# One DMA for four batches in the state copies of a two-layer decoder step

## Chip, cores and metric

One core of one Trainium2 chip. The metric is the device time of one execution in microseconds, the median of three runs: 3177.38 us (3150.85 to 3177.47).

## What is computed

The reference is one inference step of a two-layer decoder for a prompt of 512 tokens and 8 sample sequences of 8 tokens each. Layer 0 mixes a sparse attention (A) and a dilated one (B), layer 1 is a three-branch sparse attention (C); each is followed by a ConvFFN. Beside the activations the step returns the states moved on by 8 rows. Of these, two matter here:

```python
kv_b = jnp.concatenate([state_kv, jnp.stack([kb, vb], 2)], 1)
return mix, ..., kv_b[:, -B_BUF:]          # B_BUF = 2048 rows of 1024 floats, 8 batches
win = jnp.concatenate([state_win, kv[:, :, 4:]], 1)
return ..., win[:, -C_BUF:]                # C_BUF = 512 rows of 256 floats, 8 batches

def conv_ffn(x, prev, w_up, conv_w, conv_b, w_down):
    ext = jnp.concatenate([prev, x @ w_up], 1)
    c = conv_b + conv_w[0] * ext[:, :n] + ...
    gate, val = jnp.split(c, 2, axis=-1)
    return (jax.nn.gelu(gate) * val) @ w_down, ext[:, n:]
```

So rows 8 to 2047 of each batch's old B state become rows 0 to 2039 of the new one, and likewise 504 rows of the C window. Nothing is computed on them.

## The kernel before

The kernel runs as a row of phases with a barrier after each. The two ConvFFN phases (`ffn_phase`, names `ffn0` and `ffn1`) take their input from SBUF (`keep.xh`, `keep.xl`: the high and the low part of each float32 value) and stream their weights from HBM.

The up-projection is a loop of 11 steps. A step makes four blocks of 128 hidden columns: two slots `s`, each with a gate and a value block. For each slot:

- SP loads `w[:, s]` in two DMAs of 512 KB (line 1637), as soon as VectorE has made the low part of what was there (`w_low`). A piece of it is 128 floats, 512 bytes.
- ScalarE makes the high part `wh` (`split_high`, line 1757), VectorE the low part `wl` (`split_low`, line 208). Both exist once for each slot, and the loads of a slot run about one step ahead of the matmuls.
- TensorE multiplies the block, three products for each of 8 slices of the 1024 inputs (`split_product`, line 216), with 24 x 2 matmuls a block.
- ScalarE and VectorE evacuate it (1777, 1840, 1841), and do the convolution and the GELU.

ScalarE's step is written out in this order: first `state_copy.step`, then for slot 0 two evacuations, `split_high` for the next step, the convolution and the GELU, then the same for slot 1. So each copy is issued behind the GELU of the step before, and everything of a step of ScalarE stands behind its copy's issue, though not behind the copy itself.

`StateCopy` spreads the copying over the steps. Each phase has half of the batches, 4 of 8. `step` issues 185 rows of 4 KB for each of its batches, straight from HBM to HBM, on ScalarE's DMA queue (line 1561). After the loop `rest` issues for each batch the last 5 rows (1568) and the whole C window, 504 rows of 1 KB (1569). The down-projection follows: 22 loads of 512 KB (1646), their high and low parts, matmuls (1729 to 1731), and two small stores of the convolution's tail in 11 of its turns, 2 rows and 16 rows of 512 floats (1807, 1808), also on ScalarE's queue. At the end of ScalarE's program `state_copy.wait` waits until all copies have landed: each DMA adds 16 to `copied`.

ScalarE's queue is called q10 in the trace, SP's q1. Both feed the same 16 DMA engines.

Of the kernel before, what the change touches and what calls it, by code (L numbers as in the profile page):

```python
# [26 lines left out]
NB, NS = 8, 8  # L27
# [5 lines left out]
PAST = 2048  # L33
# [10 lines left out]
C_WIN = 512  # L44
# [6 lines left out]
NF = D_FF // P  # L51
# [21 lines left out]
class Phase:  # L73


    def __init__(self, nc, ctx, name):
        self.nc, self.ctx, self.name, self.sems = nc, ctx, name, []
        self.body = ExitStack()
# [1233 lines left out]
class Norm:  # L1312
# [67 lines left out]
    def wait(self, e, t):  # L1380

        e.wait_ge(self.normed_left, t + 1)
        e.wait_ge(self.normed_right, t + 1)
# [162 lines left out]
class StateCopy:  # L1546
# [1 line left out]


    ROWS = (PAST - NS) // (NF // 2)  # L1550
    COUNT = 16 * (NB // 2) * (NF // 2 + 2)

    def __init__(self, io, half, copied):
        self.src_b, self.dst_b, self.src_c, self.dst_c = io["state_b_kv"], io["o_s_b_kv"], io["state_c_kv"], io["o_s_c_win"]
        self.batches, self.copied = range(half * NB // 2, (half + 1) * NB // 2), copied
        self.before = half * self.COUNT

    def step(self, e, i):

        for b in self.batches:  # L1560
            e.dma_start(self.dst_b[b, bass.ds(i * self.ROWS, self.ROWS), :],
                        self.src_b[b, bass.ds(i * self.ROWS + NS, self.ROWS), :]).then_inc(self.copied, 16)

    def rest(self, e):

        done = self.ROWS * (NF // 2)
        for b in self.batches:
            e.dma_start(self.dst_b[b, done:PAST - NS, :], self.src_b[b, NS + done:PAST, :]).then_inc(self.copied, 16)  # L1568
            e.dma_start(self.dst_c[b, 0:C_WIN - NS, :], self.src_c[b, NS:C_WIN, :]).then_inc(self.copied, 16)  # L1569

    def wait(self, e):

        e.wait_ge(self.copied, self.before + self.COUNT)


def ffn_phase(nc, name, w_up, conv_w, conv_b, w_down, prev, g, b, p_tail, s_tail, y, state_copy, keep):
# [13 lines left out]
    with phase(nc, name) as p:  # L1590
# [173 lines left out]
        def _(act):  # L1764
# [24 lines left out]
            with act.Fori(0, LOOPS - 1) as i:  # L1789
                step(i, True)  # L1790
            step(LOOPS - 1, False)
            state_copy.rest(act)
            act.wait_ge(hid_done, 4 + 2 * NF)
# [29 lines left out]
        def _(dve):  # L1823
# [42 lines left out]
            with dve.Fori(0, LOOPS - 1) as i:  # L1866
                step(i, True)
# [867 lines left out]
```

## Time and profile before

| | |
|---|---|
| median of three runs | 3177.38 us |
| profiled execution | 3177.38 us, span 3175.6 us |
| granted TensorE clock, mean | 0.848 of full |
| TensorE matmul busy | 2628.4 us, 83% |
| VectorE, ScalarE, GpSimd busy | 47%, 28%, 4% |
| first ConvFFN | about 1155 to 1640 us |
| second ConvFFN | about 2681 to 3169 us |
| bytes moved on ScalarE's queue | 83.75 MB, 6.9% of the 16 DMA engines' span |

Busy times are of one execution under the profiler. A packet in the DMA views is one piece that one engine moves; packets under 512 bytes count among those under 2 KB and under 8 KB as well. The share of a queue is the time that its packets took, as a share of 16 engines over the window; packets overlap at their ends, and a packet is counted where it starts, so in a short window the sum can pass 100%.

### The profile page before, as it was taken

The numbers are of one execution on the slowest core, as the hardware profiler recorded it, in microseconds if no ns is written. First come the engines' busy times: TensorE is split into PE (matmuls) and PEld (weight loads), VectorE is DVE, ScalarE is ACT, GpSimd is POOL, SyncE is SP. The second block draws the span as 40 slices with busy tenths as digits, with TensorE's granted clock in tenths as the row PEclk, the third lists the DMA queues.
The fourth block names the chain that finished last, engine by engine and source line by source line (L and its number), as shares of the span: only waits on it lengthen the run. The fifth ranks groups of instructions, "written<-read, shape, count | busy, mean of one in ns | idle before, by whom it ended". The sixth has DMA issues, their size and how long they took to land. (4 is left out here: it accounts for less than half of the span.)

```text
span 3175.6 us, 38646 instructions
## 1 busy us (share of the span) xinstructions
PE 2628.4 (83%) x13802; PEld 2005.9 (63%) x13802; DVE 1479.0 (47%) x2970; ACT 885.1 (28%) x1465; POOL 140.4 (4%) x404
## 2 busy tenths in 40 slices
PE   5996588868699869998969669995777776999896
PEld 1992333335455669997859555553556555999785
DVE  2224467745543545554442135763444444455444
ACT  1111111112122324443332023442332322444332
POOL 0000000000000011110010000000000001111001
PEclk9997588878655879999979657997888877999998
DMA  3444453232200236554213411205122211656521
GB/s 81 131 160 136 139 192 133 100 122 107 73 28 25 69 99 204 196 194 141 76 40 101 103 45 41 75 8 154 60 120 97 83 67 45 196 197 203 177 78 43
DMA packets 210583, 344.27 MB, mean 108 GB/s; under 512 B 34542, under 2 KB 146334, under 8 KB 206474
## 3 DMA queue, kind: packets, MB, share of 16 engines
q1 hardware_dynamic: 194992, 204.40, 21.3%
q10 hardware_dynamic: 12012, 83.75, 6.9%
q0 software_dynamic: 3456, 54.53, 4.5%
q8 instruction: 71, 1.16, 0.2%
q14 instruction: 52, 0.43, 0.0%
HBM read 315.74 MB, written 97.35 MB: 130 GB/s over the span
## 5 line engine op out<-in xcount | busy, mean ns | idle before, releaser
L216 PE MATMUL ffn_acc<-x_h,ffn_wh 128*128 128x288 f32 x1408 | 302.9, 297 | 6.0 <-DVE ffn_wl L208 6.0
L216 PE MATMUL ffn_acc<-x_l,ffn_wh 128*128 128x288 f32 x1408 | 302.6, 297 | 0.0
L216 PE MATMUL ffn_acc<-x_h,ffn_wl 128*128 128x288 f32 x1408 | 302.5, 297 | 0.0
L216 PEld LDWEIGHTS ffn_acc<-x_h,ffn_wh 128*128 128x128 f32 x1408 | 228.1, 190 | 6.2 <-issue 6.2
L216 PEld LDWEIGHTS ffn_acc<-x_h,ffn_wl 128*128 128x128 f32 x1408 | 227.9, 189 | 0.0
L216 PEld LDWEIGHTS ffn_acc<-x_l,ffn_wh 128*128 128x128 f32 x1408 | 227.8, 189 | 0.0
L1729 PE MATMUL ffn_acc<-ffn_wh,x_h 128*128 128x512 f32 x440 | 175.3, 399 | 23.8 <-DVE ffn_wl L208 23.8
L208 DVE TENSOR_TENSOR ffn_wl<-ffn_w,ffn_wh 128x2048 fp32r<-128x2048 f32 (+1 forms) x88 | 154.5, 1756 | 72.8 <-ACT ffn_wh L1757 72.8
L1730 PE MATMUL ffn_acc<-ffn_wl,x_h 128*128 128x512 f32 x440 | 173.3, 394 | 0.0
L1731 PE MATMUL ffn_acc<-ffn_wh,x_l 128*128 128x512 f32 x440 | 173.0, 393 | 0.0
L208 DVE TENSOR_TENSOR x_l<-ffn_hid,x_h 128x1152 fp32r<-128x1152 f32 x44 | 59.7, 1357 | 170.4 <-ACT x_h L1797 170.4
L560 PE MATMUL pc_logit<-pc_kT,pc_q 64*128 64x128 f32 (+3 forms) x256 | 112.8, 525 | 14.2 <-DMA pc_q<-hT_c 14.2
L620 ACT ACTIVATE pc_probs<-pc_shifted,pc_nmax 128x128 f32<-128x128 f32 (+3 forms) x128 | 71.9, 562 | 157.8 <-DVE pc_nmax L639 157.8
L1840 DVE COPY ffn_ext<-ffn_acc 128x224 f32<-128x224 f32 x88 | 34.1, 388 | 175.1 <-PE ffn_acc L216 175.1
L639 DVE CUSTOM_DVE_ANT_0 pc_shifted<-pc_logit,pc_table 128x128 f32<-128x128 f32 (+3 forms) x128 | 62.6, 489 | 109.3 <-PE pc_logit L560 109.0
L1729 PEld LDWEIGHTS ffn_acc<-ffn_wh,x_h 128*128 128x128 f32 x440 | 83.8, 191 | 41.5 <-issue 24.2
L2199 PE MATMUL sc_tps<-ident,sc_kv 128*128 128x128 f32 x384 | 67.0, 326 | 51.5 <-DMA sc_kv<-cache_c_kv,chunk_row 25.3
L588 PE MATMUL pc_out<-pc_pT,tok_c 128*64 128x128 f32 x640 | 105.3, 299 | 0.0
L1797 ACT CAST x_h<-ffn_hid 128x1152 fp32r<-128x1152 f32 x44 | 50.9, 1156 | 192.0 <-PE ffn_acc L1731 183.2
L560 PE MATMUL pab_logit<-pab_kT,pab_q 64*128 64x128 f32 (+3 forms) x128 | 84.5, 762 | 20.1 <-DMA pab_q<-hT_ab 20.1
L1201 PE MATMUL sb_outp<-sb_v,sb_pT 128*64 128x512 f32 x160 | 91.3, 738 | 8.8 <-DVE sb_pT L1298 8.8
L216 PE MATMUL proj_ab_acc<-x_h,proj_ab_wh 128*128 128x288 f32 x368 | 80.0, 299 | 19.1 <-DVE proj_ab_wl L208 19.1
(404 smaller groups left out, 5170.3 us busy)
## 6 DMA issues: line engine op xcount, KB each, us to landing
out_s_b_kv<-state_b_kv ACTq DMA_DIRECT2D x88, 740.0 KB, 8.0
ffn_w<-ffn_up SPq DMA_DIRECT2D x88, 512.0 KB, 5.1
ffn_w<-ffn_down SPq DMA_DIRECT2D x44, 512.0 KB, 3.6
sb_k<-state_b_kv SPq DMA_DIRECT2D x8, 2048.0 KB, 13.0
sb_v<-state_b_kv SPq DMA_DIRECT2D x8, 2048.0 KB
proj_ab_w<-w_in_ab SPq DMA_DIRECT2D x11, 1024.0 KB, 5.4
pc_table<-vec_up SPq DMA_DIRECT2D x8, 1280.0 KB, 8.0
proj_c_w<-w_in_c SPq DMA_DIRECT2D x7, 1024.0 KB, 5.5
```

Of the source, the lines that this page charges most:

```text
L208: return dve.tensor_tensor(low, whole, high.bitcast(F32), ALU.subtract)
L216: done = pe.matmul(o, weights, x, start=start, stop=stop)
L560: mm = pe.matmul(logit[s % 4][:, 0:L], q[:, n % 3, i * P:(i + 1) * P], kT[:, br, g, 0:L], start=True, stop=not sel)
L588: last = pe.matmul(out[n % 2][half * HD:(half + 1) * HD, i * P:(i + 1) * P], v, pT[:, s % 2, kt * P:(kt + 1) * P], start=(part == 0 and kt ...
L620: act.activation(probs[:, s % 4, 0:L], shifted[:, s % 4, 0:L], ACT.Exp, bias=nmax[:, s % 4:s % 4 + 1], scale=-1.0, accum_out=total[:, s % ...
L639: dve.tensor_tensor_reduce(out=shifted[:, s % 4, 0:L], in0=logit[s % 4][:, 0:L], in1=bias, scale=-1.0, scalar=FLOOR, op0=ALU.add, op1=ALU. ...
L1201: pe.matmul(outp[0:R, :], pT[:, t, :], v[:, b % 2, t, :], start=(t == 0), stop=False)
L1729: pe.matmul(down_acc[t][:, :], part[0], wide[0], start=(f == 0), stop=False)
L1730: pe.matmul(down_acc[t][:, :], part[0], wide[1], start=False, stop=False)
L1731: last = pe.matmul(down_acc[t][:, :], part[1], wide[0], start=False, stop=(f == NF - 1))
L1797: act.copy(hh[:, n % 3, :, 0:T], hid[:, 2 * f2:2 * f2 + 2, :]).then_inc(d_high, 1)
L2199: last = pe.transpose(tps[n % 2][0:rows, i * width:(i + 1) * width], src, keep.ident[:, :])
```

## The change

The loops over batches are gone. One DMA takes a slice of four batches, so its access pattern has the batch as its outer dimension: 4 blocks of 185 rows, one batch (2048 rows) apart. The same holds for the two kinds of DMA in `rest`. A phase issues 11 + 2 copies instead of 44 + 8, and the count that is waited for goes with it.

```diff
-    COUNT = 16 * (NB // 2) * (NF // 2 + 2)
...
-        self.batches, self.copied = range(half * NB // 2, (half + 1) * NB // 2), copied
-        self.before = half * self.COUNT
+        self.b, self.copied, self.before = slice(half * NB // 2, (half + 1) * NB // 2), copied, half * 16 * (NF // 2 + 2)
...
-        for b in self.batches:
-            e.dma_start(self.dst_b[b, bass.ds(i * self.ROWS, self.ROWS), :],
-                        self.src_b[b, bass.ds(i * self.ROWS + NS, self.ROWS), :]).then_inc(self.copied, 16)
+        e.dma_start(self.dst_b[self.b, bass.ds(i * self.ROWS, self.ROWS), :],
+                    self.src_b[self.b, bass.ds(i * self.ROWS + NS, self.ROWS), :]).then_inc(self.copied, 16)
...
-        for b in self.batches:
-            e.dma_start(self.dst_b[b, done:PAST - NS, :], self.src_b[b, NS + done:PAST, :]).then_inc(self.copied, 16)
-            e.dma_start(self.dst_c[b, 0:C_WIN - NS, :], self.src_c[b, NS:C_WIN, :]).then_inc(self.copied, 16)
+        e.dma_start(self.dst_b[self.b, done:PAST - NS, :], self.src_b[self.b, NS + done:PAST, :]).then_inc(self.copied, 16)
+        e.dma_start(self.dst_c[self.b, 0:C_WIN - NS, :], self.src_c[self.b, NS:C_WIN, :]).then_inc(self.copied, 16)
...
-        e.wait_ge(self.copied, self.before + self.COUNT)
+        e.wait_ge(self.copied, self.before + 16 * (NF // 2 + 2))
```

## Rows read from the trace of the kernel before

**Rows 1.** The page, part 1: busy time by engine

```profile
PE 2628.4 (83%) x13802; PEld 2005.9 (63%) x13802; DVE 1479.0 (47%) x2970; ACT 885.1 (28%) x1465; POOL 140.4 (4%) x404
```

**Rows 2.** The chain that ended last, in order of time: start, duration, what

```profile
2695.50 283.26 PE ffn_acc L216 x2112
...
2982.29 0.61 ACTq L1569
...
2986.12 0.61 ACTq L1569
2986.83 1.16 ACT x_h L1797
...
3167.08 1.66 POOLq L97
```

**Rows 3.** The waits: who for whom, us in total, times, longest

```profile
ACT ffn_wh L1757 <- DMA ffn_w<-ffn_up: 27.5, 4, 12.3
```

**Rows 4.** The DMA issues: count, size, median us to landing

```profile
out_s_b_kv<-state_b_kv ACTq DMA_DIRECT2D x88, 740.0 KB, 8.0
ffn_w<-ffn_up SPq DMA_DIRECT2D x88, 512.0 KB, 5.1
...
out_s_c_win<-state_c_kv ACTq DMA_DIRECT2D x8, 504.0 KB, 4.8
...
out_s_b_kv<-state_b_kv ACTq DMA_DIRECT2D x8, 20.0 KB, 4.4
```

**Rows 5.** ScalarE's timeline in the first ConvFFN: start, duration, queue, line

```profile
1168.54 3.07 ACTq L1561 DMA_DIRECT2D out_s_b_kv<-state_b_kv  x4
...
1203.99 2.83 ACTq L1561 DMA_DIRECT2D out_s_b_kv<-state_b_kv  x4
...
1223.03 1.92 ACT L1757 CAST ffn_wh<-ffn_w 128x2048 fp32r<-128x2048 f32 x1
...
1228.92 0.70 ACT L1787 ACTIVATE mixT<-mixT 128x592 f32<-128x592 f32 x1 [2.42 <-DVE mixT L1850]
1229.55 2.85 ACTq L1561 DMA_DIRECT2D out_s_b_kv<-state_b_kv  x4
...
1433.87 2.49 ACTq L1561 DMA_DIRECT2D out_s_b_kv<-state_b_kv  x4
```

**Rows 6.** DMA view, 232 to 236 us: a store of 72 rows alone

```profile
DMA packets 84, 0.17 MB, mean 41 GB/s; under 512 B 12, under 2 KB 12, under 8 KB 84
```

**Rows 7.** DMA view, 3017.27 to 3024.54 us: one turn of the down-projection

```profile
GB/s 0 0 0 11 11 11 113 57 0 0 0 90 34 68 90 248 293 417 428 406 406 304 90 11 0 0 0 0 0 0 0 0 0 0 0 0 0 0 0 0
...
q10 hardware_dynamic: 36, 0.04, 2.1%
```

**Rows 8.** DMA view, 1455 to 1458 us: the rest copies begin

```profile
DMA packets 41, 0.31 MB, mean 104 GB/s; under 512 B 16, under 2 KB 32, under 8 KB 32
```

**Rows 9.** DMA view, 1232 to 1240 us: queue, packets, MB, share

```profile
q10 hardware_dynamic: 121, 3.03, 95.8%
q1 hardware_dynamic: 205, 0.10, 4.9%
```

**Rows 10.** DMA view, 1458 to 1462 us: the C window copies

```profile
q10 hardware_dynamic: 99, 0.93, 74.0%
```

**Rows 11.** DMA view, 1182 to 1194 us: weight loads alone

```profile
q1 hardware_dynamic: 4327, 2.18, 68.5%
```

**Rows 12.** DMA view, 1175 to 1179 us: weights and copies together

```profile
q10 hardware_dynamic: 64, 1.52, 103.9%
q1 hardware_dynamic: 64, 0.03, 3.7%
```

**Rows 13.** Windows: us, busy PE, PEld, DVE, ACT, POOL; granted clock; DMA

```profile
1168.00:1181.00 13.00, 11.32 (x74) 11.33 (x75) 4.35 (x4) 3.58 (x3) 4.83 (x10) 0.81 0.84 286
```

**Rows 14.** DMA view, 2993 to 3140 us: loads of the down-projection

```profile
q1 hardware_dynamic: 4750, 9.14, 19.4%
```

## Prediction

> **What bounds the kernel now.** I read the page first: TensorE is busy 83% of the span, the DMA engines much less, so what matters is where TensorE is kept waiting [rows 1]. Both ConvFFN phases carry the changed copies. The chain of work that ended last shows the second of them: one stretch of 283.26 us of up-projection matmuls, then a short hand-over in which the chain runs through ScalarE's own DMA issues of lines 1568 and 1569, then the down-projection [rows 2]. So in the up-projection TensorE alone sets the pace, and the copies lie beside it. The waits say how well: in both phases ScalarE waits for up-projection weights four times only, 27.5 us in all, at the starts [rows 3]. The list of DMA issues gives what is moved: 88 copies of 740 KB of the B state (4 batches in each of 22 steps), 8 rests of 20 KB, 8 copies of 504 KB of the C window, and beside them 88 weight loads of 512 KB [rows 4]. ScalarE's timeline gives the rhythm: the copies of a step are issued at 1203.99 and those of the next at 1229.55, so a step takes 25.6 us; the copies of the last step of this phase go out at 1433.87 [rows 5].
>
> **What the change does, part by part.** The four copies of a step (one for each batch, each a contiguous block of 185 rows, 757,760 bytes) become one DMA of four such blocks, with the gap from batch to batch between them. The bytes are the same. Two things change: the number of issues, and the shape that is dealt out to the 16 DMA engines.
>
> *Issues removed.* In a step three of four issues go: four take 2.83 us on ScalarE, so some 2.1 us of it [rows 5]. They are hidden, for TensorE is working on blocks for which PSUM and weights are ready, and without them ScalarE would only wait longer for its next block. At the end of the loop eight issues become two. These are on the path [rows 2]: from 2982.29 to 2986.12 seven of the eight start 0.64 us apart, so six fewer give back 3.8 us, 7.6 us for both phases. Registers and the semaphore count (12 DMAs waited for instead of 52 a phase) cost nothing, since this wait is met long before the phase ends.
>
> *How a DMA is dealt out.* Here I looked for transfers with few leading rows. A store of 72 rows of 2304 bytes leaves 84 packets: 72 of data and 12 under 512 bytes, which are its completions, one from each engine that took part [rows 6]. So 12 engines shared it, a divisor of 72, not 16. In one turn of the down-projection a store of 2 rows and one of 16 rows leave 36 packets on ScalarE's queue: 2 + 2 and 16 + 16 [rows 7]. A contiguous block, on the other hand, is cut in 16 whatever its rows: the rest copy of 5 rows leaves 16 packets of 1280 bytes and 16 completions, and nine packets of the next copy make up the 41 [rows 8]. The copies of a step likewise are 64 packets of 757,760 / 16 = 47,360 bytes, 4 to an engine (3.03 MB, with completions) [rows 9]. With the batches as an outer dimension the block is no longer contiguous as a whole; its leading count is 4. By what the 72-row and the 2-row stores show, 4 engines will carry all of it and 12 will carry none.
>
> The Trainium skill, page "DMA: Bandwidth & Descriptors", section on why a DMA increments its semaphore by 16, has the rule: the engine count is the largest number up to 16 that divides the slowest dimension that isn't 1. By that rule it is 4 for this change, and the trace agrees for the 72 and the 2 rows; the same page's advice to coalesce small transfers into a large one would speak for the change, but 740 KB isn't small.
>
> *What four engines need.* With all 16 at work, the burst of a step takes 8 us for 4 packets on each engine: 95.8% of 16 x 8 us = 122.6 us for 64 packets, 1.92 us each, and 8 us / 4 = 2.0 us with what lies between [rows 9]. I take 2.0 us. On four engines each has 16 such packets a step: 32 us, where there were 8. Bounds: the best slices of the down-projection's loads reach 428 GB/s, 26.75 a engine [rows 7], which would give 757,760 / 26,750 = 28.3 us; the C copies ran at 0.93 MB in 74.0% of 64 us, 19.6 GB/s [rows 10], which gives 38.7 us. I keep near the first row, as it is the same copy.
>
> *What else these engines must carry.* The weights of a step, 4 x 512 KB in pieces of 512 bytes, are 4096 packets, 256 on each engine. In a stretch with nothing but them, 4327 packets took 68.5% of 192 us, 30.4 ns each [rows 11]. So 7.8 us a step on every engine. Four engines then need 32 + 7.8 = 39.8 us for a step that now takes 25.6.
>
> *Who gives way.* Between 1175 and 1179, when weights and copies both wait, 64 packets of the copies' queue (32 large ones and their completions) go with 64 of the weights' queue [rows 12]. One for one: a weight packet of 512 bytes for each 2 us packet. With 16 large packets and a completion or two in its way, a weight load on these engines gets some 17 of its 256 packets through in 32 us, and a load is done only when all engines are. So the weights stand still until the copy is through.
>
> The same page, section on queues, rings and completion order, says that an engine takes a whole packet of some 9 to 17 descriptors from one ring before it turns to the next. By that the weights could get many pieces in a turn, which would be rival (b) below and 3226 us instead of 3485; here the trace has one record for one.
>
> *What a late weight does.* ScalarE makes the high part of the next step's weights between its evacuations, and issues the next copy only behind that; VectorE's low part, the next load on SP and TensorE's next half step all hang on it. So the copy of step n, the weights of step n+1 and the issue of copy n+1 form a ring. Once round: 2.0 us from issue to first packet (copies issued from 1229.55 ran from 1232 [rows 5, 9]; I take 2.5 for it), 32 us of copy, about 1 us for the last weights, then 6.5 us from the second split (1223.03) to the next issue (1229.55) [rows 5]: 42 us. It can't be under 39.8, and some weights always fit into the 9 us without copy. TensorE's 25.6 us are hidden in it; also with the clock that falls in a wait: after the wait at the first step 13 us had a mean of 0.81 of the upper level, 2.5 us lost [rows 13].
>
> *The sum for one phase.* Step 0: the copy is issued at 1168.54, its packets begin near 1170.2 and end near 1202.2; some 200 of 256 weight packets follow, 6.1 us; 6.5 us later, at 1214.8, comes the next issue, 10.8 later than the 1203.99 of now [rows 5]. Nine more rounds at 42 instead of 25.6: 147.6 us. The last copy and the rests (a C block of 516,096 bytes on one engine is 21.8 us) end about 57 us after the last issue. The down-projection begins about 30 us after it and would find its first loads in, since these are issued ahead of the last copy; I count 0 (bounds 0 and 10). Less 3.8 for the issues: 10.8 + 147.6 - 3.8 = 154.6 us a phase. Nothing outside the two phases changes. Both: 309 us. The profiled execution took 3177.38 us, which is also the median of the three runs (3150.85 to 3177.47): 3177 + 309 = 3486.
>
> **Rivals.**
> (a) *The four blocks are each cut in 16 and dealt over all engines.* Then 64 packets, 4 on an engine, as now, and the time is 3177 - 7.6 = 3170, no slower. For it: the contiguous block is cut in 16 here. Against: the 72-row store was not spread evenly although its 72 pieces could have been. It decides if the completions of a step's copy are 16 and not 4.
> (b) *Four engines, but the weights get past.* If an engine served several weight pieces for each copy piece, or the copy were cut into small ones, the up-projection would keep its 25.6 us and the copies would pile up into the down-projection. The four engines then need, from about 2696 on, 11 x 39.8 + 536,576 bytes at 23.7 GB/s (22.6) + the down-projection's 22 loads of 16 packets at 96 ns (34) [rows 14] + 5 for small loads: 500 us, to 3196, where the last work now ends at 3168.7 [rows 2]. 28 us a phase, 56 - 7.6 for both: 3226. Against it stands the one-for-one row.
> (c) *The ring is tighter or wider.* At 28.3 us and a round of 36.1: 7 + 9 x 10.5 - 3.8 = 98 a phase, 3373. At 38.7 us and 49.7 a round: 17.5 + 9 x 24.1 - 3.8 = 231 a phase, 3639.
>
> **Chances.** Four engines with starved weights, (c) within it: 0.80. (b) 0.07. (a) 0.11. 0.02 is left for a gain that I don't see. The likeliest is the first; I say 3485. The range takes in (c) on both sides and a little under it for a part of the copies that spills without harm: 3340 to 3645; it leaves out (a) and (b). About 1% (32 us) is what a measurement tells from no change. Faster by over that: 0.02; within: 0.11, which is (a); slower: 0.87, with (b) in it.
>
> **What would show it.** 22 copy issues of 2960 KB with a landing of 34 us or more, 4 completions each; large packets of the same size, 16 in a row on 4 engines, so the DMA share falls to about a quarter in such stretches; copy issues 42 us apart; ScalarE's waits for up-projection weights at some 20 with 10 to 20 us each, TensorE's waits for the low part the same; up-projection stretches of about 430 us where 283 were; a down-projection of unchanged length. Wrong would be: a landing near 10 us (then (a)), or landings of 34 us and more with no waits for weights (then (b)).

## The result, and the profile after

The changed kernel takes 3463.38 us (median of 4 runs, 3436.59 to 3471.76), against 3169.93 us before it (median of 4). The ratio is 1.0924, its 95% interval [1.0862, 1.0985]: slower by 9%. The profiled execution after is one of 3461.7 us, span 3459.9.

The DMA issues after, in the columns of [rows 4]:

```profile
out_s_b_kv<-state_b_kv ACTq DMA_DIRECT2D x22, 2960.0 KB
ffn_w<-ffn_up SPq DMA_DIRECT2D x88, 512.0 KB, 5.7
...
out_s_c_win<-state_c_kv ACTq DMA_DIRECT2D x2, 2016.0 KB
```

22 copies of four blocks took the place of 88. How they are carried stands in the DMA view of 1289 to 1320 us, a stretch in which a copy is always in flight (queue, packets, MB, share of 16 engines):

```profile
DMA packets 152, 3.45 MB, mean 111 GB/s; under 512 B 4, under 2 KB 80, under 8 KB 80
## 3 DMA queue, kind: packets, MB, share of 16 engines
q10 hardware_dynamic: 76, 3.41, 25.4%
q1 hardware_dynamic: 76, 0.04, 0.4%
```

The 76 packets of ScalarE's queue are 72 large ones (3.41 MB / 47,360 bytes) and 4 completions under 512 bytes: four engines finished one copy, and 25.4% of 16 engines is four engines always at work. 18 large packets an engine in 31 us are 1.72 us each; the 25.4% give 1.75 us, 27.1 GB/s. And against 76 packets of the copies' queue stand exactly 76 of the weights' queue: one for one, as in [rows 12]. Equal counts over 31 us could also come of equal groups that take turns, but the same holds within 1.8 us, about one large packet's time (1290.9 to 1292.7 us):

```profile
q10 hardware_dynamic: 4, 0.19, 24.3%
q1 hardware_dynamic: 4, 0.00, 0.4%
```

Each of the four engines moved one large piece and one weight piece. By the Trainium skill, page "DMA: Bandwidth & Descriptors", section on why a DMA increments its semaphore by 16, an outer dimension of 4 means 4 engines; the trace agrees, with its 4 completions. The same page's section on queues, rings and completion order has an engine take a packet of some 9 to 17 descriptors from one queue before it turns to the next; here the measured turn of one and one, the 4 to 4 above, decides.

What this does to a weight load, in a DMA view of 1290 to 1294 us (the median us to landing is the last number), and to those who wait, in the waits (who for whom: us, times, longest):

```profile
ffn_w<-ffn_up SPq DMA_DIRECT2D x1, 512.0 KB, 40.9
```

```profile
DVE ffn_wl L208 <- ACT ffn_wh L1753: 345.8, 32, 33.7
ACT ffn_wh L1753 <- DMA ffn_w<-ffn_up: 316.8, 14, 31.8
...
PE ffn_acc L216 <- DVE ffn_wl L208: 217.5, 12, 24.1
...
PE ffn_acc L1725 <- DVE ffn_wl L208: 69.2, 4, 20.8
ACT ffn_wh L1795 <- DMA ffn_w<-ffn_down: 66.4, 4, 28.5
```

ScalarE's 27.5 us of waits for up-projection weights [rows 3] have become 316.8 us, and the first three lines are the path of the loss, in the order second, first, third: a late load, a late high part, a late low part, and TensorE at rest. ScalarE's timeline shows the rhythm (lines renumbered by 4; 1558 is the copy, 1753 the high part of the weights):

```profile
1135.75 0.83 ACTq L1558 DMA_DIRECT2D out_s_b_kv<-state_b_kv  x1
...
1184.73 0.69 ACTq L1558 DMA_DIRECT2D out_s_b_kv<-state_b_kv  x1
...
1210.78 0.67 ACTq L1558 DMA_DIRECT2D out_s_b_kv<-state_b_kv  x1
...
1248.36 1.90 ACT L1753 CAST ffn_wh<-ffn_w 128x2048 fp32r<-128x2048 f32 x1 [31.28 <-DMA ffn_w<-ffn_up]
...
1262.19 0.67 ACTq L1558 DMA_DIRECT2D out_s_b_kv<-state_b_kv  x1
...
1287.21 0.66 ACTq L1558 DMA_DIRECT2D out_s_b_kv<-state_b_kv  x1
...
1492.51 0.66 ACTq L1558 DMA_DIRECT2D out_s_b_kv<-state_b_kv  x1
...
1517.86 0.66 ACTq L1558 DMA_DIRECT2D out_s_b_kv<-state_b_kv  x1
...
1583.91 0.27 ACTq L1803 DMA_DIRECT2D out_p_ffn<-ffn_tail_rows  x1
```

The issues don't stand evenly. A gap of 51.4 us (1210.78 to 1262.19), with a wait of 31.28 us in it, takes turns with one of 25.0 us (to 1287.21) in which nothing is waited for. A short step sends its copy while the last one is still running; the two run back to back, and all weights of two steps pass behind them.

The chain that ended last shows the same in the second ConvFFN, and what comes behind it:

```profile
2952.78 40.10 PE ffn_acc L216 x288
2993.12 32.03 another core or an unknown queue
3025.28 1.91 ACT ffn_wh L1753
...
3216.71 32.49 DMA ffn_w<-ffn_down
3249.23 1.04 ACT ffn_wh L1795
3250.27 1.05 ACT x_h L1793
3251.32 28.51 another core or an unknown queue
```

Two of these stretches have no name in the chain, but they end where ScalarE's timeline has waits for weight loads of the same length:

```profile
3025.28 1.90 ACT L1753 CAST ffn_wh<-ffn_w 128x2048 fp32r<-128x2048 f32 x1 [31.82 <-DMA ffn_w<-ffn_up]
...
3279.85 1.04 ACT L1795 CAST ffn_wh<-ffn_w 128x1024 fp32r<-128x1024 f32 x1 [28.53 <-DMA ffn_w<-ffn_down]
```

The 32.49 and 28.51 us are the first loads of the down-projection, which starve in the same way.

**The ledger**, from the profiled executions. I measure from the first copy's issue to the last one's (ten rounds), and from there to the first tail store of the down-projection.

| first ConvFFN | before | after | difference |
|---|---|---|---|
| ten rounds of copy issues | 1168.54 to 1433.87: 265.3 | 1135.75 to 1517.86: 382.1 | +116.8 |
| last copy issue to first tail store | to 1476.92: 43.0 | to 1583.91: 66.0 | +23.0 |

The first tail store before, the end of the 43.0 us:

```profile
1476.92 0.28 ACTq L1807 DMA_DIRECT2D out_p_ffn<-ffn_tail_rows  x1
```

That is +139.8 us. In the second, from the first copy issue to the last VectorE piece of the chain, 474.1 us (2694.67 to 3168.7) became 617.1 (2835.95 to 3453.0): +143.0. Both make 282.8 of the 284.3 us between the two profiled executions. Ahead of the first ConvFFN the execution after was 32.8 us shorter and between the two 34.3 us longer; these nearly cancel. They go with the granted clock: in phases that the change doesn't touch, the attention stretch ahead of the first ConvFFN had a mean of 0.70 of the upper level before and 0.77 after, while the logits of the attention between the two (line 560) took a mean of 525 ns before and 589 after. Windows (us, busy of PE, PEld, DVE, ACT, POOL, clock, DMA share, GB/s), of the kernel before:

```profile
700.00:1155.00 455.00, 379.77 (x1501) 240.10 (x1499) 221.53 (x585) 110.42 (x244) 12.96 (x10) 0.70 0.17 57
```

and of the kernel after:

```profile
700.00:1122.00 422.00, 344.95 (x1482) 221.69 (x1484) 220.45 (x585) 109.76 (x244) 12.94 (x10) 0.77 0.18 62
```

Such a swing of 1% from one execution to the next is in all that follows, so I read totals to 1% and the phases by their traces.

### The profile page after: what moved, and what is told of

Read it like the earlier page. It is cut to its first block and busy times, and to the rows that moved or that the text cites. A ratio compares the mean times of both kernels' runs of the same rounds, so it can differ in the third digit from the quotient of the medians.

```text
span 3459.9 us, 38384 instructions
## 1 busy us (share of the span) xinstructions
PE 2655.9 (77%) x13798; PEld 2027.6 (59%) x13802; DVE 1477.0 (43%) x2970; ACT 885.0 (26%) x1465; POOL 177.5 (5%) x404
## 5 line engine op out<-in xcount | busy, mean ns | idle before, releaser
L216 PE MATMUL ffn_acc<-x_h,ffn_wh 128*128 128x288 f32 x1408 | 313.6, 306 | 217.5 <-DVE ffn_wl L208 217.5
L216 PEld LDWEIGHTS ffn_acc<-x_h,ffn_wh 128*128 128x128 f32 x1408 | 236.7, 197 | 220.0 <-issue 220.0
L216 PE MATMUL ffn_acc<-x_l,ffn_wh 128*128 128x288 f32 x1408 | 310.2, 303 | 0.0
L216 PEld LDWEIGHTS ffn_acc<-x_l,ffn_wh 128*128 128x128 f32 x1408 | 236.0, 196 | 0.0
L216 PEld LDWEIGHTS ffn_acc<-x_h,ffn_wl 128*128 128x128 f32 x1408 | 235.2, 196 | 0.0
L1753 ACT CAST ffn_wh<-ffn_w 128x2048 fp32r<-128x2048 f32 x44 | 84.0, 1910 | 316.8 <-DMA ffn_w<-ffn_up 316.8
L560 PE MATMUL pc_logit<-pc_kT,pc_q 64*128 64x128 f32 (+3 forms) x256 | 127.9, 589 | 15.7 <-DMA pc_q<-hT_c 15.7
L588 PE MATMUL pc_out<-pc_pT,tok_c 128*64 128x128 f32 x640 | 118.9, 328 | 0.0
L588 PEld LDWEIGHTS pc_out<-pc_pT,tok_c 128*64 128x64 f32 x640 | 82.1, 162 | 25.7 <-issue 22.8
L1727 PEld LDWEIGHTS ffn_acc<-ffn_wh,x_l 128*128 128x128 f32 x440 | 84.6, 192 | 18.1
```

The costliest lines, as they stand in the source:

```text
L216: done = pe.matmul(o, weights, x, start=start, stop=stop)
L560: mm = pe.matmul(logit[s % 4][:, 0:L], q[:, n % 3, i * P:(i + 1) * P], kT[:, br, g, 0:L], start=True, stop=not sel)
L588: last = pe.matmul(out[n % 2][half * HD:(half + 1) * HD, i * P:(i + 1) * P], v, pT[:, s % 2, kt * P:(kt + 1) * P], start=(part == 0 and kt ...
L1727: last = pe.matmul(down_acc[t][:, :], part[1], wide[0], start=False, stop=(f == NF - 1))
L1753: act.copy(wh[:, s, :, :], w[:, s, :, :]).then_inc(w_high, 1)
```

## The experiments

The theory: the outer dimension of 4 puts a copy on four engines, where weight pieces wait one for one behind large copy pieces; ScalarE, VectorE, TensorE and the next copy wait for the weights. Rivals: it is the merging itself; it is the rests; it is a fixed price of any copy that isn't on 16 engines.

**Merged, but dealt to 16.**

```diff
-        e.dma_start(self.dst_b[self.b, bass.ds(i * self.ROWS, self.ROWS), :], ...)
+        dst, src = (a.rearrange("b r d -> b (r d)") for a in (self.dst_b, self.src_b))
+        n = self.ROWS * D
+        e.dma_start(dst[self.b, bass.ds(i * n, n)].rearrange("b (p c) -> p b c", p=16),
+                    src[self.b, bass.ds(i * n + NS * D, n)].rearrange("b (p c) -> p b c", p=16)).then_inc(self.copied, 16)
```

and the rests alike.

> Merged as in the change, 13 issues a phase, but each block is cut in 16 and the cut is the outer dimension, so that all 16 engines carry it. Theory (the 4 engines are the cause): 16 completions a copy, the up-projection's ten rounds of copy issues take 265 us as before, not 382; total as before less up to 7.6 us for 12 issues on the path, 3160 to 3170. Rival (the merging itself costs: one big DMA for four): 10 rounds in 382 us and 3463 as the change.

3165.4 us (3151.7 to 3204.0), beside 3168.7 before. The ratio is 1.012 [1.006, 1.018], but the kernel below that leaves the step copies out altogether had 1.016 in the same comparison, with the runs of before between 3118.6 and 3215.5; a hundredth isn't told apart here. Its trace decides. The DMA issues, the view of 1303 to 1316 us, and the first and the last copy of the phase:

```profile
out_s_b_kv<-state_b_kv ACTq DMA_DIRECT2D x22, 2960.0 KB, 11.6
```

```profile
q10 hardware_dynamic: 80, 3.03, 60.0%
```

```profile
1164.78 0.77 ACTq L1560 DMA_DIRECT2D out_s_b_kv<-state_b_kv  x1
...
1430.47 0.61 ACTq L1560 DMA_DIRECT2D out_s_b_kv<-state_b_kv  x1
```

80 packets are 64 large ones and 16 completions. Ten rounds take 265.7 us (1164.78 to 1430.47), and from there to the first tail store 40.1 instead of 43.0. One DMA for four batches costs nothing in either stretch; the 3 us on the path are there, and too small to be seen in the total.

**Not merged, but dealt to 4.** From the kernel before:

```diff
-            e.dma_start(self.dst_b[b, bass.ds(i * self.ROWS, self.ROWS), :], ...)
+            n = self.ROWS * D
+            dst = self.dst_b.rearrange("b r d -> b (r d)")[b, bass.ds(i * n, n)].rearrange("(p c) -> p c", p=16)
+            src = self.src_b.rearrange("b r d -> b (r d)")[b, bass.ds(i * n + NS * D, n)].rearrange("(p c) -> p c", p=16)
+            e.dma_start(dst.rearrange("(q j) c -> j q c", j=4), src.rearrange("(q j) c -> j q c", j=4)).then_inc(self.copied, 16)
```

> The kernel before with its 44 copies of a step kind a phase, one for each batch, but each dealt to 4 engines by an outer dimension of 4 (same pieces of 47,360 bytes). Theory: ten rounds take some 382 us as in the change, 3410 to 3450 (the rests are spread, so the down-projection loses less than the change's 23 us a phase). Rival (merging): as before, 3170.

3421.8 us, ratio 1.0965 [1.0901, 1.1030]. Ten rounds: 379.1 us (1146.90 to 1526.04). The first and the last copies, and the waits:

```profile
1146.90 3.52 ACTq L1564 DMA_DIRECT2D out_s_b_kv<-state_b_kv  x4
...
1526.04 2.68 ACTq L1564 DMA_DIRECT2D out_s_b_kv<-state_b_kv  x4
```

```profile
ACT ffn_wh L1759 <- DMA ffn_w<-ffn_up: 312.2, 14, 31.9
```

The same 14 waits and 312 us, with no DMA merged. With the run above it is a table of two by two: the engine count carries the loss of the rounds, the merging no more than 3 of its 117 us.

**Only the rests merged** (shown here), and **only the step copies merged**, written in the same way; the count that is waited for goes with each:

```diff
-        for b in self.batches:
...
+        four = slice(self.batches[0], self.batches[-1] + 1)
+        e.dma_start(self.dst_b[four, done:PAST - NS, :], self.src_b[four, NS + done:PAST, :]).then_inc(self.copied, 16)
+        e.dma_start(self.dst_c[four, 0:C_WIN - NS, :], self.src_c[four, NS:C_WIN, :]).then_inc(self.copied, 16)
```

> Only the rests after the loop are merged (4 engines), the step copies are as before. Theory: the down-projection's first loads were issued ahead of them; ten rounds 265 us, nothing lost behind, 7.6 us saved: 3160 to 3172. Rival (the rests make the 23 us that each down-projection lost): 3205 to 3216.

> Only the step copies are merged (4 engines), the rests are issued for each batch as before. Theory: ten rounds 382 us as in the change, and as with four DMAs of 4 engines some 50 us instead of 66 from the last copy's issue to the first tail store: 3463 - 2 x 14 = 3435. Rival (merging adds to the engine count's cost): rounds longer than with four DMAs on 4 engines, 379 us, by more than 5 us in ten.

Rests only: 3163.3 us, ratio 1.006 [0.999, 1.012]; ten rounds 265.2 us (1132.49 to 1397.71) and 40.0 to the first tail store. By themselves the merged rests cost nothing and give back 3 us. Step copies only: 3435.8 us; ten rounds 382.1 (1136.67 to 1518.80), then 51.1 us (to 1569.86). So of the change's 23.0 us in the down-projection the step copies make 8 and the merged rests 15 more, but only where the last copies still run. That the rests then queue behind them on the same four engines is my reading of it.

**The step copies left out.** That part of the new B state isn't written; the count that is waited for goes with it.

```diff
...
-                state_copy.step(act, i)
```

> The copies of the steps are left out (that part of the new B state isn't written), the rests stay. Shows what the spread copies cost before. Theory: they are hidden, ten rounds take 254 to 265 us and the total is 3155 to 3170. Rival (they already cost in the kernel before, and the change only made it more): under 3140.

3165.7 us (3137.1 to 3197.6), beside 3168.7. From the transposes at the start of the phase to the first tail store:

```profile
1128.87 4.87 PE L1692 MATMUL ffn_acc<-ident,ffn_hid 16*128 16x16 f32 x44
...
1444.11 0.27 ACTq L1806 DMA_DIRECT2D out_p_ffn<-ffn_tail_rows  x1
```

That is 315.2 us. Before, it was 1161.82 to 1476.92, 315.1. The copies on 16 engines were free.

**Five and eight engines**, in four DMAs as above, with `p=20, j=5` and `p=32, j=8`:

> As the run with four DMAs of 4 engines, but the outer dimension is 5 (pieces of 37,888 bytes, 16 to an engine in a step). Theory (a round is the copy's time on one engine at the measured 27.0 GB/s, plus 7.8 us of weights, plus 2.4 us): 22.4 + 7.8 + 2.4 = 32.6 us, ten rounds 326 us, the total 3169 + 2 x (61 + 5) = 3300. Rival (some fixed cost of a copy that isn't on 16 engines): 382 us and 3420, as with 4.

> The same with an outer dimension of 8 (pieces of 23,680 bytes, 16 to an engine). Theory: 14.0 + 7.8 + 2.4 = 24.2 us is under TensorE's 25.6 us, so nothing shows: ten rounds 265 us, 3160 to 3180. Rival (every halving of the engines costs in proportion): about half of the change's loss, 3290.

Five: 3319.0 us, ratio 1.0547 [1.0446, 1.0648], ten rounds 330.3 us (1161.08 to 1491.43). Eight: 3201.2 us (3153.2 to 3212.9), ratio 1.011 [0.996, 1.025], which is unclear; but ten rounds take 265.6 us (1164.87 to 1430.43) and the way to the tail store 43.2, as before. What the profiled execution has more lies between the ConvFFNs (1255.8 us from the tail store to the next phase's first copy, where there were 1217.8). So the rule of these expectations holds to about 1 us: a round is the engine time of a step's copy plus 7.8 us of weights plus 2.4, or TensorE's 25.6, whichever is longer. The 2.4 was taken from the 4 engines (38.2 us, the mean of a pair); 5 should give 32.6 and gave 33.0 over the ten, 8 should stay under 25.6 and did. The first round is the longest (49.0 us with 4 engines, 43.8 with 5); the other nine took 37.0 and 31.8 us, 1.2 and 1.6 us over the engines' time. The total with 5 engines, 3319, is 19 us over the 3300 expected; the rounds (4 us over, in each phase) and the way to the tail store (43.0, nothing lost where 5 was expected) don't explain that, and it stays open.

**Weight loads cut to one piece for each engine.** The change's kernel, in which the loads after the first step fetch 16 pieces and not 1024. The up-projection then runs on weights that aren't its own.

```diff
...
+            with sp.Fori(0, LOOPS - 1) as i:
+                for s in range(2):
+                    sp.wait_ge(w_low, i * 2 + (s + 3))
+                    for part in range(2):
+                        src = wv[0:16, 0, bass.ds(i * 2 * P + (2 * P + s * P + part * D_FF), P)]
+                        sp.dma_start(w[0:16, s, 0, part * P:(part + 1) * P], src).then_inc(w_in[s], 16)
```

> The change's kernel (4 engines, 46 KB pieces), but after the first step the up-projection's weight loads fetch only one piece of 512 bytes for each engine (16 in all, instead of 1024) into the same slots; the matmuls run on weights that are not this step's, so the result is not the reference's. Semaphores, matmuls, splits and copies are unchanged. Theory (weight pieces behind copy pieces are what holds a round): two pieces of a slot pass within 4 us, well inside a step's slack, so after a first round of up to 49 us the rounds fall to 25.6 us: ten rounds 265 to 290 us. The copies (28 us a step) pile up into the down-projection, whose loads then starve for longer: 66 to 90 us from the last issue to the first tail store; total 3200 to 3300. Rival (something else of a copy on few engines slows the step, ScalarE's queue or memory traffic): rounds of 38 us, 382 us, 3460.

3252.0 us, beside 3171.4 before in the same comparison. ScalarE's timeline:

```profile
1139.07 0.82 ACTq L1558 DMA_DIRECT2D out_s_b_kv<-state_b_kv  x1
...
1174.98 0.68 ACTq L1558 DMA_DIRECT2D out_s_b_kv<-state_b_kv  x1
...
1404.62 0.66 ACTq L1558 DMA_DIRECT2D out_s_b_kv<-state_b_kv  x1
...
1481.22 1.04 ACT L1800 CAST ffn_wh<-ffn_w 128x1024 fp32r<-128x1024 f32 x1 [28.80 <-DMA ffn_w<-ffn_down]
1488.65 0.27 ACTq L1808 DMA_DIRECT2D out_p_ffn<-ffn_tail_rows  x1
```

Ten rounds in 265.5 us, with the same copies on the same four engines. So neither the copies' issue nor their traffic slows a step: only the weights behind them do. (The small loads take away the weights' engine time as well as their place behind the copies; the next two runs tell these apart.) The backlog goes where it must: 84.0 us instead of 43.0 from the last issue to the first tail store, with the down-projection's loads 28.8 us late, 2 x 41 us in all, the 81 us of the total.

**Small pieces on four engines.** Pieces of 1 KB (a quarter of the columns to each engine), and of 2368 bytes (`p=320, j=4`):

```diff
-            e.dma_start(self.dst_b[b, bass.ds(i * self.ROWS, self.ROWS), :], ...)
+            dst, src = (a[b].rearrange("r (q c) -> q r c", q=4) for a in (self.dst_b, self.src_b))
+            e.dma_start(dst[:, bass.ds(i * self.ROWS, self.ROWS), :],
+                        src[:, bass.ds(i * self.ROWS + NS, self.ROWS), :]).then_inc(self.copied, 16)
```

> 4 engines again, same bytes, four DMAs a step, but in pieces of 1 KB (185 rows of a quarter of the columns on each engine) instead of 46 KB. Theory (one piece for one is what starves the weights): 256 weight pieces get by in 256 x (0.03 + 0.05) = some 20 us, so ScalarE waits little for up-projection weights and ten rounds take 265 to 300 us; the copies pile up (740 pieces at 0.05 us and the weights are 45 us of an engine a step) and the phase waits for them at its end: 3250 to 3330. Rival (the capacity of four engines sets the pace whatever the piece): rounds of 38 us and more, 382 us and over, 3430 and over.

> 4 engines, four DMAs a step, pieces of 2368 bytes (320 to an engine in a step, 0.088 us each at 27 GB/s). With 46 KB pieces the weights wait, with 1 KB pieces they come in 5.4 us and ScalarE is held 22 us a step in its issue because its queue is full. Theory (engine time decides: 28.0 + 7.8 us a step on each of the four, whichever of the two waits takes the difference): ten rounds 370 to 390 us again, total 3400 to 3460, with both waits present and smaller. Rival (there is a piece size at which both get past): ten rounds under 340 us, total under 3350.

At 1 KB my theory missed: 3445.9 us, ratio 1.0935 [1.0816, 1.1055], ten rounds 388.1 us (1159.16 to 1547.25), where it had 265 to 300. The rival beside it came true: what four engines can carry sets the pace, whatever the piece. Half of the theory held. The issues of the copies (ns: min, median, max) and of the weights, with their landings, from the rows of the two lines, and ScalarE's timeline:

```profile
L1562 ACTq DMA_DIRECT2D out_s_b_kv<-state_b_kv x88: 644/7517/12630, 1159.2 to 3259.5; - x88
```

```profile
L1638 SPq DMA_DIRECT2D ffn_w<-ffn_up x88: 372/412/4206, 1147.5 to 3201.4; - x88
...
  ACT ffn_wh L1758: 27.7, 4
...
DMA to landing us min/median/max: 4.2/5.4/16.2
```

```profile
1316.76 21.99 ACTq L1562 DMA_DIRECT2D out_s_b_kv<-state_b_kv  x4
1339.02 1.28 ACT L1778 ACT_TABLE_LOAD   x1 [22.17 <-issue]
...
1354.75 21.99 ACTq L1562 DMA_DIRECT2D out_s_b_kv<-state_b_kv  x4
```

The weights do get past: ScalarE waits for them 27.7 us in all, as before. But an issue of 185 pieces for each engine now holds ScalarE, 7.5 us at the median, 22 us for the four of a step, and the rounds are 38.0 us again. The shortest of these issues took 0.64 us for the same 185 pieces, so it isn't the number of pieces alone that takes the time. I read the rest as waiting for room behind earlier pieces; no row shows it directly. In 1329 to 1333 us, copies alone:

```profile
q10 hardware_dynamic: 379, 0.39, 27.2%
```

That is 42.2 ns a piece on each of four engines, 31.2 us for the 740 of a step; with 7.8 us of weights it makes 39.0, beside rounds of 38.0. At 2368 bytes both waits are present (44.5 us for weights, 7 times; 378.7 us behind issues, 19 times), ten rounds take 364.3 us (1152.55 to 1516.77) and the total 3392.4 us, ratio 1.066 [1.050, 1.082], 6 and 8 us under the ranges that I had given them. Gaps of 33.4 and 38.3 us take turns here; their mean of 35.9 is the 35.8 of 28.0 + 7.8 on each of the four engines. So the piece size chooses who waits; the four engines' time sets how long.

## Why the prediction came out as it did

Forecast 3485 us, measured 3463. Step by step:

- **Four engines, 12 idle.** Right: 4 completions, 25.4% of 16 engines. The 72-row and the 2-row stores [rows 6, 7] told it.
- **The weights starve, one piece for one.** Right: 76 to 76 packets, a landing of 40.9 us; the run with tiny loads shows that a step is slowed only through the weights. What I hadn't seen is that letting them past doesn't help as long as four engines must carry the same bytes (1 KB pieces).
- **A packet at 2.0 us.** Mis-sized: 1.72 to 1.75 us. The 2.0 was taken with all 16 engines at work; in the merged kernel on 16, too, the share of 60.0% of 13 us gives 1.95 us a packet. What the 16 contend for isn't shown. A copy on four engines is 28 us, not 32. My bound of 28.3 from the best slices [rows 7] was the better value.
- **A round of 42 us.** This is the term that was off by most: nine rounds were to cost 147.6 us, and cost 103.2 (333.1 against 229.9). Most of that is the packet again: with 28.0 us for the copy the ring's own sum is 2.5 + 28.0 + 1 + 6.5 = 38.0, and the pairs of gaps have a mean of 38.2; 3.8 us nine times are 34. The other 10 us come of the order of events, which I had wrong. I had every copy wait for the weights behind the one before. In truth a long gap (51.4) and a short one (25.0) take turns, two copies run back to back, and only once in two steps does the hand-over of splits and issue lie bare; the nine rounds hold five short gaps and four long ones. That both orders have nearly the same mean is luck. The first round was 13.5 us longer where I had 10.8.
- **The down-projection, 0 (bounds 0 and 10).** Missed, and outside the bounds: 23.0 us in the first phase, 26.8 with the saved issues. I had its first loads slip in ahead of the last copy. Since the last gap is a short one, 25.4 us (1492.5 to 1517.86), the copy before still ran then, and there was no room to slip in; the merged rests then added their part. This order is read from the issues. Where the last step copies are spread over 16 engines, the same merged rests cost nothing.
- **The issues, 3.8 us saved a phase.** About right: 43.0 became 40.1 where nothing else hindered.
- **Sum.** 154.6 us a phase against 139.8 and 143.0. The miss of 44 us in the rounds and of 27 in the down-projection partly cancel, so that 3485 lies within 22 us of 3463 is in part luck. With the packet right and all else as I had it, the sum would have been 6.8 + 9 x 12.4 - 3.8 = 114.6 us a phase and 3406 us in all, 57 us too fast.
- **The rivals.** (a) needed 16 completions, there are 4. (b) needed weights that get past at no price. With 1 KB pieces they do get past, and the time is lost all the same, in a wait that I had not listed: the held issue. So (b) as I gave it, 3226 us with copies that pile up freely, is shown only by the run that takes the weights away, and its backlog cost 41 us a phase and not 28, though its engines had 7.8 us a step less to carry. I had added up the engines' time to the end of the phase; but the down-projection can't begin before its loads are past the backlog. (c) came nearest at its lower end: 28.3 us of copy against 28.0. But there I took the engines' own time, 36.1, for the round, where my ring gives 38.3. Its upper end has a slip: the ring gives 48.7 us a round, not 49.7, and so 3620 us, not 3639.
- **The signs.** ScalarE's waits for up-projection weights were 14 with a mean of 22.6 us, not some 20 of 10 to 20, since the long waits come once in two steps. The issues stand 51.4 and 25.0 us apart, not 42. The 4 completions and the quarter of the DMA share were as forecast; the landing of the copies themselves isn't in the trace.

No version beat the kernel before beyond what its runs differ. The merged copy on 16 engines is as fast within that and has fewer issues.

## What to carry to other kernels

Before several DMAs are made into one, ask what becomes the outermost dimension: a contiguous block was spread over all 16 engines by itself, and an outer loop of 4 batches took that away. Count the completions of a DMA in the trace (packets under 512 bytes) to see how many engines it uses. In these runs the background transfer was free as long as its time on one engine, plus that of the loads on the same engine, was under the step of 25.6 us: with 8 engines (21.8 us) it was, with 5 (30.2) no longer. Cutting it into small pieces doesn't change that sum, only which engine waits.

## What the runs showed that I had not expected

- A copy from HBM to HBM runs at 27.1 GB/s on an engine when four work (1.75 us for 47,360 bytes), and at 24.3 when all 16 do (1.95 us).
- An issue on ScalarE can hold the engine while earlier pieces are pending: 0.66 us for 16 large pieces an engine, but 7.5 us at the median (0.64 to 12.6) for 185 pieces of 1 KB. SP is held too: in the kernel after, the longest of its 88 issues of weight loads took 35 us.

```profile
L1633 SPq DMA_DIRECT2D ffn_w<-ffn_up x88: 372/431/35044, 1124.2 to 3192.5; - x88
```

- The steps fall into pairs of 51.4 and 25.0 us although every step has the same work.
